# One table word per block in a mixture-of-experts loop, the next row tile turned first, the list loaded in two parts

**Profiler page.** One profiled execution on the slowest core, in us unless ns is written; L12 is line 12 of the kernel. 1 busy time (PEld: TensorE's weight loads), 2 busy tenths in 40 slices (PEclk: granted clock), 3 DMA queues, 4 the chain that ended last, 5 costly groups with the idle time before them and its releaser, 6 DMA issues. The chain is left out here.

```text
span 1919.5 us, 55830 instructions
## 1 busy us (share of the span) xinstructions
PE 1541.8 (80%) x17568; PEld 999.4 (52%) x17569; DVE 1015.9 (53%) x2033; ACT 712.8 (37%) x1398; POOL 548.3 (29%) x704
## 2 busy tenths in 40 slices
PE   3999879985899999943887888878888887888840
PEld 2777558863676666632444444444444444444420
DVE  5578778973578888872333332333333334333328
ACT  2313462236576666512323221232222234331217
POOL 0000010000001111122444444444544544544443
PEclk9999889996899999966999999999999999999975
DMA  7657674229433333258879753788567699873247
GB/s 300 220 198 268 204 251 143 88 66 341 167 111 111 120 112 113 97 206 298 320 233 353 248 172 70 272 308 293 172 191 244 220 373 400 282 265 87 38 93 319
DMA packets 130625, 401.51 MB, mean 209 GB/s; under 512 B 15183, under 2 KB 69839, under 8 KB 101760
## 3 DMA queue, kind: packets, MB, share of 16 engines
q1 hardware_dynamic: 95936, 343.85, 47.4%
q0 software_dynamic: 33616, 55.63, 13.3%
q10 hardware_dynamic: 1008, 1.22, 0.2%
HBM read 327.71 MB, written 75.04 MB: 210 GB/s over the span
## 5 line engine op out<-in xcount | busy, mean ns | idle before, releaser
L2034 PE MATMUL psum_gate_up<-gate_up_now,xT 128*32 128x256 f32 x9088 | 535.9, 389 | 172.6 <-DVE xT L2244 169.0
L2034 PEld LDWEIGHTS psum_gate_up<-gate_up_now,xT 128*32 128x32 f32 x9088 | 297.0, 112 | 411.2 <-issue 165.9
L1974 POOL DMA_INDIRECT x_kept<-y_rows,add_index x144 | 230.9, 1603 | 394.6 <-DVE y_rows L2262 387.7
L2047 PE MATMUL psum_y<-down_now,hT 128*32 128x256 f32 x4544 | 274.0, 381 | 5.2 <-issue 3.2
L2087 ACT ACTIVATE gate_silu<-psum_gate_up 128x128 f32<-128x128 f32 x142 | 39.1, 275 | 479.0 <-PE psum_gate_up L2034 479.0
L2047 PEld LDWEIGHTS psum_y<-down_now,hT 128*32 128x32 f32 x4544 | 150.2, 110 | 107.8 <-issue 20.2
L520 PE MATMUL proj_bank<-x_hi,w_hi 128*128 128x512 f32 x448 | 182.4, 407 | 19.8 <-DVE w_lo L632 8.8
L2250 DVE TENSOR_TENSOR hidden<-gate_silu,psum_gate_up 128x128 f32<-128x128 f32 x142 | 40.4, 285 | 298.2 <-ACT gate_silu L2087 236.8
L1959 POOL DMA_INDIRECT x_rows<-h_kept,row_index x148 | 156.5, 1057 | 116.2 <-POOL row_index L1949 102.4
L521 PE MATMUL proj_bank<-x_lo,w_hi 128*128 128x512 f32 x448 | 177.3, 396 | 0.0
L522 PE MATMUL proj_bank<-x_hi,w_lo 128*128 128x512 f32 x448 | 177.1, 395 | 0.0
(11 more groups left out here) (278 smaller groups left out, 2179.2 us busy)
## 6 DMA issues: line engine op xcount, KB each, us to landing
gate_up_raw<-in_w_gate_up SPq DMA_DIRECT2D x128, 1024.0 KB
down_raw<-in_w_down SPq DMA_DIRECT2D x64, 1024.0 KB
x_raw<-in_ada_w SPq DMA_DIRECT2D x16, 1024.0 KB, 4.8
w_raw<-in_w_in SPq DMA_DIRECT2D x28, 512.0 KB
x_raw<-in_xT SPq DMA_DIRECT2D x16, 512.0 KB, 9.7
q_kept<-q_stage SPq DMA_DIRECT2D x32, 256.0 KB, 2.8
q_tile<-q_kept SPq DMA_DIRECT2D x16, 512.0 KB, 4.2
wo<-w_out_kept SPq DMA_DIRECT2D x8, 1024.0 KB, 13.5
```

What stands on the lines that cost most here:

```text
L1974: pool.indirect_dma_start(io["x1_rows"], bass.IndirectOffsetOnAxis(add_index[i][:, 0:1], 0), y_rows[:, i, :], None, compute_op=ALU.add).th ...
L2034: last = mm(quarter_of(GU, q)[:, 0:QUARTER], xT[:, k, :], gu_now[:, k, q * QUARTER:(q + 1) * QUARTER], start=(k == 0), stop=(k == DC - 1))
L2047: last = mm(quarter_of(Y, q)[:, 0:QUARTER], hT[:, c, :], down_now[:, c, q * QUARTER:(q + 1) * QUARTER], start=(c == 0), stop=(c == EC - 1))
```

**Timings so far.**

| what | value |
|---|---|
| profiled execution, time | 1921.33 us |
| profiled execution, span | 1919.5 us |
| TensorE matmuls busy | 1541.8 us, 80% |
| VectorE busy | 1015.9 us, 53% |
| ScalarE busy | 712.8 us, 37% |
| GpSimd busy | 548.3 us, 29% |
| gate/up matmuls (L2034) | 535.9 us in 9088 |
| down matmuls (L2047) | 274.0 us in 4544 |
| memory traffic | 401.51 MB, 209 GB/s over the span |
| 1000 to 1800 us: TensorE busy, four stretches of 200 us | 166.10, 164.58, 163.40, 165.81 us |
| the same stretches: granted TensorE clock, share of full | 0.98, 0.98, 0.98, 0.99 |

**Task.**

```python
def _route(h, router_w, router_bias):
    scores = jax.nn.sigmoid(jnp.einsum('td,de->te', h, router_w,
                                       preferred_element_type=jnp.float32))
    sel = (scores + router_bias.astype(jnp.float32)).reshape(-1, N_GROUPS, EXPERTS_PER_GROUP)
    group_score = jnp.sum(lax.top_k(sel, TOP_K)[0], axis=-1)
    g_idx = jnp.argmax(group_score, axis=-1).astype(jnp.int32)
    in_group = jnp.take_along_axis(sel, g_idx[:, None, None], axis=1)[:, 0]
    _, local = lax.top_k(in_group, TOP_K)
    expert = (g_idx[:, None] * EXPERTS_PER_GROUP + local).astype(jnp.int32)
    gates = jnp.take_along_axis(scores, expert, axis=1)
    gates = gates / jnp.sum(gates, axis=-1, keepdims=True)
    return expert, gates

def _moe(h, router_w, router_bias, w_gate, w_up, w_down):
    bsz, seq, d = h.shape
    t = bsz * seq
    hf = h.reshape(t, d)
    expert, gates = _route(hf, router_w, router_bias)
    tk = t * TOP_K
    e_flat = expert.reshape(tk)
    tok_flat = jnp.repeat(jnp.arange(t, dtype=jnp.int32), TOP_K)
    g_flat = gates.reshape(tk)
    order = jnp.argsort(e_flat)
    e_s, tok_s, g_s = e_flat[order], tok_flat[order], g_flat[order]
    counts = jnp.bincount(e_flat, length=N_EXPERTS)
    padded = (counts + MOE_BLOCK - 1) // MOE_BLOCK * MOE_BLOCK
    start = jnp.cumsum(counts) - counts
    pend = jnp.cumsum(padded)
    pstart = pend - padded
    dest = pstart[e_s] + jnp.arange(tk, dtype=jnp.int32) - start[e_s]
    n_blocks = -(-tk // MOE_BLOCK) + N_EXPERTS
    rows = n_blocks * MOE_BLOCK
    buf_tok = jnp.zeros((rows,), jnp.int32).at[dest].set(tok_s)
    buf_g = jnp.zeros((rows,), jnp.float32).at[dest].set(g_s)
    block_expert = jnp.minimum(
        jnp.searchsorted(pend, jnp.arange(n_blocks) * MOE_BLOCK, side='right'),
        N_EXPERTS - 1).astype(jnp.int32)
    xin = hf[buf_tok].reshape(n_blocks, MOE_BLOCK, d)

    def expert_block(args):
        xb, e = args
        return (jax.nn.silu(xb @ w_gate[e]) * (xb @ w_up[e])) @ w_down[e]

    yb = lax.map(expert_block, (xin, block_expert))
    out = jnp.zeros((t, d), h.dtype).at[buf_tok].add(
        yb.reshape(rows, d) * buf_g[:, None].astype(h.dtype))
    return out.reshape(bsz, seq, d)

def reference(...):
    ...
        h = x * (1.0 + sc2) + sh2
        y = _moe(h, router_w, router_bias, w_gate[l], w_up[l], w_down[l])
        x = _layer_norm(ALPHA * x + (1.0 + g2) * y, ln_ffn_g[l], ln_ffn_b[l])
```

**Modification.** The table keeps three words per block: a packed word, the list column and the number of blocks. The packed word holds whether the next block is the first of an expert, whether this one is, the weight slot of the expert to come, and the expert. ScalarE and VectorE load this one word per block and take it apart in registers; TensorE loads none, since the semaphores of the weight copies now count per block and not per expert. ScalarE keeps the next rows, and VectorE turns them, ahead of the SiLU and of `hide`. GpSimd copies the gate weights of a block into a small ring, and VectorE reads them there. The list, now ordered by slot first and expert second, is loaded in two parts, of which the first holds eight slots of every expert, and GpSimd's first gathers wait for that part alone. Landing slots are freed once per expert, not once per piece; the gather of blocks beyond the last round is left out, and ScalarE says that all sums have landed.

```diff
-TABLE_ROWS = 6
-EXPERT, COLUMN, IS_FIRST, N_ALL, GU_SLOT, DOWN_SLOT = range(TABLE_ROWS)
+TABLE_ROWS = 3
+WORD, COLUMN, N_ALL = range(TABLE_ROWS)
+WORD_MAX = 16 * E - 1
 LIST_COLS = E * SLOTS
+EARLY_COLS = 8 * E
...
-        def blocks(engine):
-            return table_value(engine, N_ALL, 0, BLOCKS_MIN, BLOCKS_MAX)
+        def blocks(engine, but=0):
+            return table_value(engine, N_ALL, but, BLOCKS_MIN - but, BLOCKS_MAX - but)
+
+        def parts_of(word):
+
+
+            next_first, first = word & 1, (word >> 1) & 1
+            return next_first, first, word >> 4, ((word >> 2) & 3).with_bounds(min_val=0, max_val=GU_SLOTS - 1)
 
...
-            for q in range(QUARTERS):
-                sp.dma_start(quarter_of(lists, q)[:, 1:LIST_COLS, :].rearrange("p a b -> p (a b)"),
-                             io["list_rows"][:, 2:2 * LIST_COLS]).then_inc(lists_landed, 16)
+            for landed, first, last in ((early_landed, 1, EARLY_COLS), (lists_landed, EARLY_COLS, LIST_COLS)):
+                for q in range(QUARTERS):
+                    sp.dma_start(quarter_of(lists, q)[:, first:last, :].rearrange("p a b -> p (a b)"),
+                                 io["list_rows"][:, 2 * first:2 * last]).then_inc(landed, 16)
 
...
                     if e >= GU_SLOTS:
-                        last = PIECE * (piece + 1)
-                        sp.wait_ge(gu_by_act, len(GU_BY_ACT) * (e - GU_SLOTS) + sum(k < last for k in GU_BY_ACT))
-                        sp.wait_ge(gu_by_dve, len(GU_BY_DVE) * (e - GU_SLOTS) + sum(k < last for k in GU_BY_DVE))
+                        sp.wait_ge(gu_freed, e - GU_SLOTS + 1)
...
                     if e >= DOWN_SLOTS:
-                        last = PIECE * (piece + 1)
-                        sp.wait_ge(down_by_act, len(DOWN_BY_ACT) * (e - DOWN_SLOTS) + sum(k < last for k in DOWN_BY_ACT))
-                        sp.wait_ge(down_by_dve, len(DOWN_BY_DVE) * (e - DOWN_SLOTS) + sum(k < last for k in DOWN_BY_DVE))
+                        sp.wait_ge(down_freed, e - DOWN_SLOTS + 1)
...
+                ps.tensor_copy(weights[:, i:i + 1], entry_of(column, 1).bitcast(F32)).then_inc(weights_ready, 1)
                 index_of(add_index[i], column).then_inc(add_index_ready, 1)
...
-            def round_of(turn):
+            def round_of(turn, with_next=True):
                 for i in range(RING):
-                    gather(RING * turn + RING + i, i)
+                    if with_next:
+                        gather(RING * turn + RING + i, i)
                     add_rows(RING * turn + i, i, turn)
 
             pool.sem_inc(y_room, RING)
             pool.sem_inc(y_ready, 1)
             pool.wait_ge(first_quartered, 1)
             gather(0, 0)
-            for i in range(RING):
-                ps.tensor_copy(lists[:, LIST_COLS + i, 0:1], C["dead_rows"][:, i:i + 1]).then_inc(dead_ready, 1)
-            pool.wait_ge(dead_ready, RING)
-            pool.wait_ge(quartered, 1)
+            ps.memset(lists[:, LIST_COLS:, :], 0).then_inc(dead_ready, 1)
+            pool.wait_ge(dead_ready, 1)
+            ps.tensor_copy(lists[:, LIST_COLS:, 0], C["dead_rows"]).then_inc(dead_ready, 1)
+            pool.wait_ge(dead_ready, 2)
+            pool.wait_ge(early_quartered, 1)
             pool.wait_ge(table_ready, 2)
-            n_rounds = (blocks(pool) + (RING - 1)) // RING
+            last_round = (blocks(pool, but=RING) + (RING - 1)) // RING
             for i in range(1, RING):
                 gather(i, i)
+            pool.wait_ge(quartered, 1)
             round_of(0)
-            with pool.Fori(1, n_rounds) as turn:
+            with pool.Fori(1, last_round) as turn:
                 round_of(turn)
+            round_of(last_round, with_next=False)
             for i in range(RING):
-                wait_apart(pool, (table_ready, 2), (y_added[i], 16 * n_rounds))
-                wait_apart(pool, (table_ready, 2), (x_gathered[i], 16 * n_rounds + 16))
-            pool.sem_inc(all_added, 1)
+                wait_apart(pool, (table_ready, 2), (y_added[i], 16 * (last_round + 1)))
+                wait_apart(pool, (table_ready, 2), (x_gathered[i], 16 * (last_round + 1)))
...
-            def gate_up(j, e):
+            def gate_up(j):
                 pe.wait_ge(x_turned, j + 1)
                 if not isinstance(j, int) or j > 0:
                     pe.wait_ge(hidden_ready, j)
                 for k in range(DC):
                     if k in GU_BY_ACT:
-                        pe.wait_ge(gu_by_act, len(GU_BY_ACT) * e + (GU_BY_ACT.index(k) + 1))
+                        pe.wait_ge(gu_by_act, len(GU_BY_ACT) * j + (GU_BY_ACT.index(k) + 1))
                     else:
-                        pe.wait_ge(gu_by_dve, len(GU_BY_DVE) * e + (GU_BY_DVE.index(k) + 1))
+                        pe.wait_ge(gu_by_dve, len(GU_BY_DVE) * j + (GU_BY_DVE.index(k) + 1))
                     for q in range(QUARTERS):
                         last = mm(quarter_of(GU, q)[:, 0:QUARTER], xT[:, k, :],
                                   gu_now[:, k, q * QUARTER:(q + 1) * QUARTER], start=(k == 0), stop=(k == DC - 1))
                     last.then_inc(gu_chunk_done, 1)
 
-            def down(j, e):
+            def down(j):
                 pe.wait_ge(h_turned, j + 1)
                 pe.wait_ge(y_ready, j + 1)
                 for c in range(EC):
-                    if c in DOWN_BY_ACT:
-                        pe.wait_ge(down_by_act, len(DOWN_BY_ACT) * e + (DOWN_BY_ACT.index(c) + 1))
-                    else:
-                        pe.wait_ge(down_by_dve, len(DOWN_BY_DVE) * e + (DOWN_BY_DVE.index(c) + 1))
                     for q in range(QUARTERS):
                         last = mm(quarter_of(Y, q)[:, 0:QUARTER], hT[:, c, :],
                                   down_now[:, c, q * QUARTER:(q + 1) * QUARTER], start=(c == 0), stop=(c == EC - 1))
                     last.then_inc(down_chunk_done, 1)
 
-            gate_up(0, 0)
+            gate_up(0)
             pe.wait_ge(table_ready, 2)
             n = blocks(pe)
             with pe.Fori(1, n) as j:
-                following = table_value(pe, EXPERT, j, 0, E - 1)
-                before = table_value(pe, EXPERT, j - 1, 0, E - 1)
-                gate_up(j, following)
-                down(j - 1, before)
-            down(n - 1, E - 1)
+                gate_up(j)
+                down(j - 1)
+            down(n - 1)
...
-            def next_block(j):
-                next_first = table_value(act, IS_FIRST, j + 1, 0, 1)
-                expert, slot = (table_value(act, EXPERT, j + 1, 0, E - 1),
-                                table_value(act, GU_SLOT, j + 1, 0, GU_SLOTS - 1))
-                with act.If(next_first > 0):
-                    copy_gate_up(expert, slot, j, GU_BY_ACT[:-1])
-                silu(j)
+            def step(j):
+                next_first, first, expert, slot = parts_of(table_value(act, WORD, j, 0, WORD_MAX))
                 keep_x(j + 1)
                 with act.If(next_first > 0):
-                    copy_gate_up(expert, slot, j, GU_BY_ACT[-1:])
+                    copy_gate_up(expert + 1, slot, j, GU_BY_ACT[:-1])
+                silu(j)
+                with act.If(next_first > 0):
+                    copy_gate_up(expert + 1, slot, j, GU_BY_ACT[-1:])
+                with act.Else():
+                    act.sem_inc(gu_by_act, len(GU_BY_ACT))
+                if isinstance(j, int) and j == 0:
+                    act.sem_inc(gu_freed, 1)
+                else:
+                    with act.If(first > 0):
+                        act.sem_inc(gu_freed, 1)
+                        copy_down(expert, expert & 1, j - 1)
 
...
-            copy_gate_up(0, 0, None, GU_BY_ACT)
+            copy_gate_up(0, 0, None, GU_BY_ACT[:2])
+            act.wait_ge(early_landed, 16 * QUARTERS)
+            af(lists[:, 1:EARLY_COLS, 0], lists[:, 1:EARLY_COLS, 0], ACT.Identity, bias=C["quarter"]
+               ).then_inc(early_quartered, 1)
             act.wait_ge(counted, 3)
-            nc.scalar.copy(table[:, 4:6, :], B[2][0:1, :].rearrange("p (a b) -> p a b", a=2)[:, :, 0:NJ]
+            nc.scalar.copy(table[:, COLUMN:N_ALL + 1, :], B[2][0:1, :].rearrange("p (a b) -> p a b", a=2)[:, :, 0:NJ]
                            ).then_inc(table_ready, 1)
-            act.wait_ge(lists_landed, 16 * QUARTERS)
-            af(lists[:, 1:LIST_COLS, 0], lists[:, 1:LIST_COLS, 0], ACT.Identity, bias=C["quarter"]
-               ).then_inc(quartered, 1)
             keep_x(0)
+            copy_gate_up(0, 0, None, GU_BY_ACT[2:])
             copy_down(0, 0, None)
             act.wait_ge(table_ready, 2)
-            next_block(0)
+            step(0)
+            act.wait_ge(lists_landed, 16 * QUARTERS)
+            af(lists[:, EARLY_COLS:LIST_COLS, 0], lists[:, EARLY_COLS:LIST_COLS, 0], ACT.Identity, bias=C["quarter"]
+               ).then_inc(quartered, 1)
             n = blocks(act)
-            def step(j):
-                next_block(j)
```

(117 more changed lines are left out.)

3 lines of the change are left out of this document (1 added, 2 removed).

**After the run.** The kernel now needs 6.3% less time.

The changed kernel took 1801.43 us (1795.96 to 1801.64, four runs), against 1921.68 us before (1918.34 to 1924.17, four runs): a ratio of 0.9368, 95% interval 0.9345 to 0.9392. The likeliest case had been 1800 us.

The account below looks back on a forecast made before the run. TensorE was taken to set the pace of the expert loop, held up once per block by the late turned tile. Gains of 110 us (loop), 6 (start) and 7 (end) gave 1923 - 123 = 1800 us, range 1760 to 1850.

Parts of the forecast that it names:

- The reading of the idle time: Expert loop, VectorE: 2.35 us idle before it multiplies the hidden tile, explained by no engine, was read as table-word loads.
- The credit to the new order: Expert loop: turning the next row tile before the hidden tile, during the 1.93 us down product, removes nearly all 0.95 us wait.
- The least cycle: TensorE in the expert loop: without the wait for the turned tile, a block's cycle would be 3.66 + 1.93 = 5.59 us.
- The changes of expert: Weight loads waiting 80.6 us for copied weights, partly the same time as the turned-tile wait; copies can follow the matmuls.
- GpSimd's loop of scatter, gather, copy and scaling: Expert loop: GpSimd, working 3.8 of 6.6 us per block, gets one more copy; its loop should come close to 5.6 us.
- The way to a slower kernel: Row weights copied late by GpSimd hold up the scaling, loop 7 us, about 1980 us total; slower had chance 0.04.
- The loop was to give 110 us: Expert loop, 142 blocks: 110 us expected back of the 160 us TensorE waits for the turned tile.
- the start 6: Start of the stage: the second gather no longer waits for the whole list, converted at 891.03; 6 us.
- the end 7: End of the stage: no gathers of dead blocks; 7 us.
- The weights' transfers got denser: Expert loop: the weights' transfers were expected to get denser, named beside the limits on the gain, with no size given.

**Why the prediction was right, and where its steps were wrong.**

The main cause of the measured outcome is that the engines load fewer table words per block, VectorE first of all. With the loads put back on VectorE alone the kernel took 1875.5 us against 1801.4, on TensorE and ScalarE alone 1821.5, on all three 1882.0. With the old order of the queues alone back it took 1793.4, and with all loads and the old order 1924.5, and the whole gain was gone (ratio to the kernel before 0.9995, 0.9975 to 1.0015). So the loads are worth 81 us with the new order and 131 us with the old one. Some 16 us of the gain, at the start and the end of the stage, are read from the traces; no run undid them alone.

**The reading of the idle time was right.** VectorE's 2.35 us without a releaser ahead of the hidden tile was taken for loads of table words. With two loads more at the same place VectorE's idle time ahead of the weight copies was 2.58 us instead of 1.21, so 0.68 us per load (0.66 at the median of all changes of expert).
**The credit to the new order was wrong.** The step was that the turn, put ahead of the hidden tile, can run during the down product, and that this frees much of the wait. The turn does run there: within an expert gate/up products started 5.20 us apart at the median, and 5.50 with the old order. But with a single load that is worth little. Outside the changes of expert all distances together came to 610.1 us with the new order and 613.7 with the old one; the distances into a new expert's first product came to 234.4 and 220.2, so there the new order was the slower one. The changed kernel with the old order alone took 1793.4 us against 1801.4, a difference at the edge of the noise. Beside many loads the new order is worth 42 us (1924.5 against 1882.0). Either measure alone takes most of the wait for the turned tile (159.5 us before; 61.0 with one load and the old order, 4.9 with all loads and the new one), so they do not add up.

**The least cycle was mis-sized.** Busy times were added: 3.66 + 1.93 = 5.59 us. In the changed kernel gate/up products that wait for nothing start 5.18 us apart, since the down product starts 3.45 us after a gate/up product that is recorded as 3.64 long, and the next one 1.73 us after a down product recorded as 1.92. So there was 0.41 us per block, 58 us over 142 blocks, more to win than the sum knew. The timeline of the kernel before had the first of the two already, 3.47 us behind a gate/up product that started at 1307.76:

```profile
1311.23 1.92 PE L2047 MATMUL psum_y<-down_now,hT 128*32 128x256 f32 x32
```

The Trainium skill, "TensorE: Matmul & The Clock Gate", section "Step-by-step: what each phase is for", says that the draining of one matmul overlaps the filling of the next. The starts here, 0.19 us ahead of the recorded end at each seam, agree with that; the ends are modelled, so the 0.19 is no measure of the drain.

**The changes of expert were mis-sized the other way.** The copies of new weights were to follow the matmuls as they go. They did not: weight loads still waited 76.3 us for copied weights, against 80.6 before, and the 31 distances into a new expert's first product fell from 237.0 to 234.4 us only. VectorE's loads no longer delay the copies so much, but the scaling ahead of them in VectorE's queue now waits for the row weights that GpSimd copies (196.0 us in 107 blocks). With that copy moved to the gather of the same block, the wait fell to 27.2 us and the kernel to 1747.5 us. The 54 us are what the change loses through this one copy. That GpSimd's loop of scatter, gather, copy and scaling would come close to 5.6 us was right: scalings were 5.43 us apart, behind the 5.18 of the matmuls. They held up matmuls late in a long expert (21 distances of 5.4 to 5.6 us, against 68 of 5.1 to 5.25), and above all the copies at the change that followed. The way to a slower kernel, this loop at 7 us, was a right mechanism with too high a price.

**The sum held in part because two errors went opposite ways.** The loop was to give 110 us and gave 100.4; the start 6 and gave 5.8; the end 7 and gave 9.9; 3.7 us lie in small differences around. Within the 110, more was to be had from the matmuls than assumed and less came from the changes of expert: 2.6 us. That the total fell on 1800 us is luck to that extent.

**Not settled.** With all loads and the old order back the whole kernel took what it had taken before, though its start and end stayed some 15 us shorter. In its trace the loop is 22.7 us longer than before, and gate/up products took 21.4 us longer, 21 of them largely at the lower clock where the kernel before had 6. The clock thus covers nearly all of that difference, and 18.6 us between the changed kernel and the same with the old order. What in each variant makes the clock fall at a change of expert was not tried, and no other addition (the branches that count copies per block, slots freed once per expert) was undone alone. The weights' transfers got denser, as expected: 347 GB/s at a DMA share of 0.95 in 1400 to 1600 us, where it had been 278 GB/s, and TensorE was busy 174.15 us there against 185.94 in 1000 to 1200 us; what this costs was not isolated.

**What to carry to other kernels.**

Idle time without a releaser ahead of an instruction can be register loads in that engine's own queue: count them, and price them by putting two more in the same place. When a cause can be taken away by two measures at once, undo each alone and both together, since here one was worth 42 us or nothing that could be shown, by whether the other was there. And look at what a value's new maker must do first: a copy of 0.2 us, put behind a scatter and a gather in another engine's queue, cost 54 us, and moving it to an earlier place in the same queue gave them back.

**What the runs showed of the hardware that was not expected.**

TensorE's granted clock was 0.97 over the loop of the changed kernel and 0.99 with the old order, at nearly the same busy share (769.39 us of 845, and 764.72 of 836). From the third product on, 12 gate/up products took over 4 us in the one and a single one in the other; with all loads and the old order 21 did, and with TensorE's and ScalarE's loads put back none. The gate/up product right after an idle time of 2.07 us at a change of expert took 5.35 us instead of 3.64 in the changed kernel; the granted clock over it was 0.68, so it ran at the lower of the clock's two levels (1.2 GHz, not 2.4) for most of it. But with the old order a product after an idle time of 1.93 us took 3.66 us, and in the changed kernel itself one after 2.39 us (at 1455.75) did too. So not every such gap is followed by the lower level. The idle times ahead of a new expert's first product were about 2.40 us at the median in the changed kernel and 1.83 with the old order; that this is why the clock fell less often there is not shown.
